# A two-layer hybrid encoder step: the projection's token-major half dealt out between hgrn's steps, hgrn's state chain split from its products, inverse roots by Sqrt and reciprocal

**Profile.** How to read it: one execution, slowest core, us unless ns; L and a number is a source line. 1 busy time by engine, 2 the same in 40 slices (tenths; PEclk the granted TensorE clock), 3 DMA queues, 4 the chain that set the end, 5 groups by cost and what they waited for, 6 DMA issues and landing times. The chain is left out here.

```text
span 4183.2 us, 39678 instructions
## 1 busy us (share of the span) xinstructions
PE 2403.0 (57%) x12928; PEld 1511.2 (36%) x12928; DVE 2463.6 (59%) x6129; ACT 767.6 (18%) x1962; POOL 2422.9 (58%) x2180
## 2 busy tenths in 40 slices
PE   7657692166574892764667891565566771013344
PEld 5546472154352550543543550443333440000011
DVE  3254449985766138977766148876665147864400
ACT  2231312211212104122222113112212112000000
POOL 0000014686776566876666466776677557777776
PEclk9768696587686896886887995786777985556678
DMA  4100137898898999987888899998899998999999
GB/s 144 38 4 3 36 128 281 266 376 337 322 342 333 367 409 337 358 315 269 288 315 307 330 405 342 339 379 326 314 373 377 389 350 307 369 398 409 408 409 381
DMA packets 356416, 1273.62 MB, mean 304 GB/s; under 512 B 44698, under 2 KB 51930, under 8 KB 351476
## 3 DMA queue, kind: packets, MB, share of 16 engines
q0 software_dynamic: 313344, 1140.99, 72.6%
q1 hardware_dynamic: 40564, 114.89, 7.3%
q10 hardware_dynamic: 2304, 15.21, 0.9%
HBM read 1265.84 MB, written 4.31 MB: 304 GB/s over the span
## 5 line engine op out<-in xcount | busy, mean ns | idle before, releaser
L2501 POOL DMA_INDIRECT slots<-in_peer_expert_u,table x1088 | 1309.0, 1203 | 1176.8 <-DVE table L1909 613.4
L1998 DVE SCALAR_TENSOR_TENSOR slots<-slots,xe 128x1024 f32<-128x1024 f32 x1088 | 1294.4, 1223 | 418.3 <-DMA slots<-in_peer_expert_u,table 339.9
L2501 POOL DMA_INDIRECT slots<-in_peer_expert_v,table x1088 | 1113.8, 1024 | 568.6 <-issue 293.6
L1187 PE MATMUL ps<-slots,band 128*32 128x512 f32 x4352 | 716.5, 790 | 734.3 <-DMA slots<-in_peer_expert_v,table 675.3
L1187 PEld LDWEIGHTS ps<-slots,band 128*32 128x32 f32 x4352 | 157.9, 132 | 1139.5 <-issue 1119.8
L713 PE MATMUL ps<-region_h,region_w 128*128 128x288 f32 (+1 forms) x1024 | 281.8, 434 | 95.9 <-ACTq L2123 56.2
L713 PEld LDWEIGHTS ps<-region_h,region_w 128*128 128x128 f32 x1024 | 211.6, 212 | 165.1 <-issue 104.6
L1155 PE MATMUL ps<-region_h,region_w 128*128 128x288 f32 (+1 forms) x1024 | 255.7, 404 | 0.1
L732 PE MATMUL ps<-arena,region_h 128*128 128x256 f32 (+5 forms) x1120 | 228.5, 359 | 19.4 <-DMA arena<-in_w_in 13.6
L1155 PEld LDWEIGHTS ps<-region_h,region_w 128*128 128x128 f32 x1024 | 192.3, 193 | 80.6 <-issue 44.2
L732 PEld LDWEIGHTS ps<-arena,region_h 128*128 128x128 f32 (+1 forms) x1120 | 180.4, 182 | 76.2 <-issue 28.4
(11 more groups left out here) (378 smaller groups left out, 3443.5 us busy)
## 6 DMA issues: line engine op xcount, KB each, us to landing
region_w<-in_w_in SPq DMA_DIRECT2D x64, 512.0 KB, 6.9
region_w<-in_peer_w_query SPq DMA_DIRECT2D x64, 512.0 KB, 20.1
slots<-in_peer_expert_u,table POOLq DMA_INDIRECT x1088, 6.5
slots<-in_peer_expert_v,table POOLq DMA_INDIRECT x1088, 6.9
arena<-in_w_in ACTq DMA_DIRECT2D x12, 1024.0 KB, 8.1
arena<-in_w_out SPq DMA_DIRECT2D x12, 1024.0 KB, 10.4
arena<-in_w_in SPq DMA_DIRECT2D x8, 1024.0 KB, 15.1
region_h<-in_w_out SPq DMA_DIRECT2D x4, 1024.0 KB, 8.4
```

Source lines behind the costliest of these rows:

```text
L1187: mm = nc.tensor.matmul(ps[32 * j:32 * j + 32, 6 + half_, :], window(m % BAND, row), ring[places.slot((1, m))][:, half_ * 512:(half_ + 1) ...
L1998: V.scalar_tensor_tensor(rows, rows, 1.0, xe[:, u, :], ALU.mult, ALU.mult, accum_out=own).then_inc(x_.u_free, 1)
L2501: G.indirect_dma_start(ring[slot], None, rows, bass.IndirectOffsetOnAxis(ap=numbers, axis=0)).then_inc(loaded[slot], 16)
```

**Starting point.**

- time, median of 3: 4197.2 us (4195.04 to 4218.51)
- profiled execution: time, span: 4185.04 us, 4183.2 us
- mean granted TensorE clock: 0.764 of full speed
- busy: TensorE, VectorE, ScalarE, GpSimd: 57%, 59%, 18%, 58%
- read from HBM: 1265.84 MB, 304 GB/s over the span
- of it by the gathers' queue: 1140.99 MB
- end of the projection (tail transposes, L742), by stage: 165.9, 1000.9, 1839.4, 2845.4 us

**Reference program.**

```python
def trunk_layer(x, ...):
    h = rms_norm(x, p['norm_mix'])
    (a_qkv, a_z, a_beta, a_alpha, b_f, b_i, b_q, b_g, c_qa, c_kva, c_kpe) = split(h @ p['w_in'])
    ...                                      # gdn
    zf = b_f                                 # hgrn, 4 heads of 64
    log_f = logaddexp(log(lb), log1p(-lb) + log_sigmoid(zf))
    k_b = (1.0 - lb) * sigmoid(-zf)
    q_b = silu(b_q)
    o_b, new_hgrn = hgrn2_chunked(q_b, k_b, b_i, log_f, hgrn_s0)
    o_b = rms_norm(o_b, p['hgrn_norm']) * silu(b_g)
    ...                                      # mla
    x = x + concat(o_a, o_b, o_c) @ p['w_out']
    x = x + peer(rms_norm(x, p['norm_ffn']), ...)   # gathers expert_u[eidx], expert_v[eidx]

def hgrn2_chunked(...):                      # chunks of 64 tokens
    def step(S, inp):
        b = cumsum(lf)
        attn = einsum('bhtd,bhtsd,bhsd->bhts', q_i, exp(b_t - b_s) below the diagonal, k_i)
        o = attn @ v_i + (q_i * exp(b)) @ S
        S = exp(b_last) * S + (k_i * exp(b_last - b)).T @ v_i
        return S, o

def rms_norm(x, g): return x * rsqrt(mean(x*x) + EPS) * g
```

**Change tried.**

- project and hgrn become one phase with no meeting between them. The token-major chunks (in the order v, g, z, z, c, c, beta/alpha) are no longer made in one go: TensorE makes 5 (g = 0) or 4 (g = 1) of the 21 or 14 units, then level 0, then one or two units before each of the levels 1 to 6, and the rest between the steps of the state chain. hgrn's tiles move to memory that does not overlap the projection's.
- ScalarE evacuates the units as plain copies; Silu is applied later, in one instruction over the gates g and in one over z.
- The products k^T v of a tile's chunks are made when the tile is opened, ahead of the chain; the chain itself has only the read q S and the update of S. The masked products are kept in SBUF. The sample tile's empty second chunk is dropped from hgrn's and gdn's chains (5 chunks in place of 6).
- Inverse roots were Ln and Exp on ScalarE; they are now Sqrt on ScalarE and reciprocal on VectorE, in the norms, hgrn, gdn and mla.
- One meeting fewer at the stage's end; semaphores are cleared by SyncE inside phases. Column loads wait for the bank's semaphore, not for one that TensorE raised after it. The interleaving tables are changed.

```diff
-TM_CHUNKS = [(W_Z, 256, T_Z, True), (W_Z + 256, 256, T_Z + 256, True), (W_BI, 256, T_V, False), (W_BG, 256, T_G, True),
+TM_CHUNKS = [(W_BI, 256, T_V), (W_BG, 256, T_G), (W_Z, 256, T_Z), (W_Z + 256, 256, T_Z + 256),
...
-BEGINS = [dict(project=0, hgrn=135, gdn=235, mla=404, out=544, route=594, end=760),
-          dict(project=0, hgrn=125, gdn=205, mla=320, out=385, route=425, end=580)]
+BEGINS = [dict(project=0, levels=88, gdn=195, mla=364, out=504, route=554, end=720),
+          dict(project=0, levels=88, gdn=165, mla=280, out=345, route=385, end=540)]
-MARKS = [dict(project=0, hgrn=185, gdn=315, mla=498, out=628, route=678, end=920),
-         dict(project=0, hgrn=205, gdn=310, mla=473, out=568, route=618, end=858)]
+MARKS = [dict(project=0, levels=112, gdn=260, mla=443, out=573, route=623, end=865),
+         dict(project=0, levels=130, gdn=262, mla=425, out=520, route=570, end=810)]
...
+        def units_before(g, lv):
+            return FIRST_UNITS[g] + (lv if g else (3 * lv + 1) // 2)
...
 # project_tensor
-            for k, (_, m, _, _) in enumerate(TM_CHUNKS + [(W_BA, 8, 0, False)]):
-                ...
-                    for c in range(KC):
-                        mm = nc.tensor.matmul(ps[0:R, 2 + b % 4, 0:m], hT[:, c, u * P:u * P + R], w[:, c, :], start=(c == 0), stop=(c == KC - 1))
 # hgrn_tensor
+            for b in range(units_before(g, 0)):
+                token_major(b)
+            pe.wait_ge(p.tail_ready, 1)
+            level(0)
+            for lv in range(1, 7):
+                for b in range(units_before(g, lv - 1), units_before(g, lv)):
+                    token_major(b)
+                level(lv)
+            ...
+            pe.wait_ge(q.decayed, 1)
+            open_tile(0)
+            token_major(units_before(g, 6) + 1)
+            open_tile(1)
+            read_state(0)
+            token_major(units_before(g, 6) + 2)
+            read_state(1)
+            for b in range(units_before(g, 6) + 3, units):
+                token_major(b)
+            if n == 3:
+                open_tile(2)
+                read_state(2)
 # one step of the chain
-                for c in range(2):
-                    pe.wait_ge(q.s_ready, 2 * k + c + 1)
-                    (q S) x2; pe.wait_ge(q.kd_ready, k + 1); (k^T v) x2
+            def read_state(k):
+                for c in chunks_of(g, k):
+                    pe.wait_ge(q.s_ready, CHUNKS[g].index((k, c)) + 1)
+                    (q S) x2
 # hgrn_scalar
-                inv_root(a, sr[:, 0:4], ss[:, 0:4], C, q.a_done, done, q.ors)
+            A_.activation(tm[:, 0:n, T_G:T_G + 256], tm[:, 0:n, T_G:T_G + 256], ACT.Silu).then_inc(q.g_ready, 1)
+            A_.activation(tm[:, 0:n, T_Z:T_Z + 512], tm[:, 0:n, T_Z:T_Z + 512], ACT.Silu).then_inc(q.a_done, done.up())
+                root(sr[:, 4 * k:4 * k + 4], ss[:, 4 * k:4 * k + 4], C).then_inc(q.ors, 1)
 # scalar: the roots
-            A_.activation(dst, src, ACT.Ln, bias=eps[0:dst.shape[0], :], scale=1.0 / m).then_inc(done_sem, done.up())
-            a.wait_ge(done_sem, done.n)
-            A_.activation(dst, dst, ACT.Exp, scale=-0.5).then_inc(last, 1)
+            return A_.activation(dst, src, ACT.Sqrt, bias=eps[0:dst.shape[0], :], scale=1.0 / m)
```

More of the change, by code:

```diff
@@ L51 @@
 STAGES = [(l, g) for l in range(DEPTH) for g in range(2)]
+CHUNKS = [[(k, c) for k, t in enumerate(ORDER[g]) for c in range(1 if HALVES[g][t] == 4 else 2)] for g in range(2)]
+LAST_OF_STREAM = [0, 3]
 MT = 3
@@ L312, in build @@
         gsum = piece(EH)
-        pools = [[ctx.enter_context(nc.semaphore(f"phase{b}_{k}")) for k in range(50)] for b in range(2)]
+        pools = [[ctx.enter_context(nc.semaphore(f"phase{b}_{k}")) for k in range(count)] for b, count in enumerate((31, 36, 50))]
         def named(b, text, first=0):
@@ L559, in hgrn_loads @@
         def hgrn_loads(sp, l, g):
-            q = hgrn
+            p, q, n = project, hgrn, len(HALVES[g])
             if g == 0:
@@ L565, in hgrn_loads @@
                                  i.state_hgrn[l, 0, h]).then_inc(q.init_ready, 16)
+            for k in range(2, len(TM_CHUNKS)):
+                sp.wait_ge(p.tm_bank, n * (k - 1))
+                load_chunk(sp, p.wtm_ready[k % 2], l, k)
             dst = (o.s_hgrn, o.p_hgrn)[g]
@@ L650, in _ @@
                 project_loads(sp, l, g, e)
-                e.until(begins["hgrn"])
-                meet(sp, 0)
+                e.until(begins["levels"])
                 hgrn_loads(sp, l, g)
                 e.until(begins["gdn"])
-                meet(sp, 1)
+                meet(sp)
                 gdn_loads(sp, l, g)
                 e.until(begins["mla"])
-                meet(sp, 0)
+                meet(sp)
                 mla_loads(sp, l, g)
                 e.until(begins["out"])
-                meet(sp, 1)
+                meet(sp)
                 out_loads(sp, l)
@@ L704, in project_tensor, with turn_tails @@
             pe.wait_ge(early_w, 6 * 16 * (s + 1))
+            def turn_tails():
+                pe.wait_ge(q.tails_in, NJ)
+                if g == 0:
+                    pe.wait_ge(q.wh_ready, 1)
+                for j in range(NJ):
+                    mm = nc.tensor.transpose(ps[0:6, 2 + j // 4, j % 4 * P:j % 4 * P + P], tails[:, j, :], ident)
+                mm.then_inc(q.tail_bank, 1)
             for j in range(16):
@@ L738, in project_tensor, with chunks_of, out_rows @@
[L738 to L743, removed]
+                if j == 13:
+                    turn_tails()
+        def chunks_of(g, k):
+            return [c for k_, c in CHUNKS[g] if k_ == k]
+        def out_rows(g, k):
+            return slice(0, C * len(chunks_of(g, k)))
@@ L745, in hgrn_tensor, with chunks_to, token_major, level @@
+        def chunks_to(g, k):
+            return sum(k_ <= k for k_, _ in CHUNKS[g])
         def hgrn_tensor(pe, g, e):
-            q = hgrn
+            p, q = project, hgrn
             n, B, E, QE, KE, zf, qh = hgrn_tiles(g)
-            now = BEGINS[g]["hgrn"]
-            e.until(now + 12)
-            for lv in range(7):
+            hT = hT_of(g)
+            chunks = TM_CHUNKS + [(W_BA, 8, T_BA)]
+            units = n * len(chunks)
+            def token_major(b):
+                k, u = divmod(b, n)
+                m, R = chunks[k][1], height(HALVES[g][u])
+                if 2 <= k < len(TM_CHUNKS):
+                    pe.wait_ge(p.wtm_ready[k % 2], 16 * (k // 2))
+                if b < 2:
+                    pe.wait_ge(p.col_read, 15 + b)
+                if b >= 2:
+                    pe.wait_ge(p.tm_read, b - 1)
+                w = (wtm[k % 2][:, 0:KC * m] if k < len(TM_CHUNKS) else wba).rearrange("p (c n) -> p c n", c=KC)
+                for c in range(KC):
+                    mm = nc.tensor.matmul(tm_place(b, m)[0:R], hT[:, c, u * P:u * P + R], w[:, c, :], start=(c == 0), stop=(c == KC - 1))
+                mm.then_inc(p.tm_bank, 1)
+            def level(lv):
@@ L788, in hgrn_tensor @@
+                mm.then_inc(q.ds_bank, 1)
+            def read_state(k):
+                u = ORDER[g][k]
+                for c in chunks_of(g, k):
+                    pe.wait_ge(q.s_ready, CHUNKS[g].index((k, c)) + 1)
+                    for r in range(2):
+                        mm = nc.tensor.matmul(o_place(k)[half(c), r * P:(r + 1) * P], qe[:, r, u * P + c * C:u * P + c * C + C],
                                               hs[:, r, :], start=False, stop=True, skip_group_check=True)
@@ L789, in hgrn_tensor @@
                     mm.then_inc(q.o_bank, 1)
-                    pe.wait_ge(q.kd_ready, k + 1)
-                    for r in range(2):
-                        mm = nc.tensor.matmul(ps[:, 3 + c, r * P:(r + 1) * P], kdt[half(c), k % 2, r * P:(r + 1) * P],
-                                              tm[half(c), u, T_V + r * P:T_V + (r + 1) * P], start=True, stop=True)
-                    mm.then_inc(q.ds_bank, 1)
-                    e.until(now + 62 + 12 * k + 6 * c)
+                    e.until(level_at(g, 7) + 6 + 3 * CHUNKS[g].index((k, c)))
@@ new lines, in hgrn_tensor @@
+            e.until(level_at(g, 7))
+            pe.wait_ge(q.decayed, 1)
[8 more added lines that the diff above has]
+            if n == 3:
+                pe.wait_ge(p.tm_read, units)
+                open_tile(2)
+                read_state(2)
@@ L1067, in mla_tensor @@
                     weigh(k - 1)
-                e.until(now + 4 * k + 4)
+                e.until(now + HEAD[g] * (k + 1))
             if g == 0:
@@ L1078, in mla_tensor @@
             weigh(7)
-            e.until(now + 36)
+            e.until(now + HEAD[g] * 9)
             if g == 1:
@@ L1200, in _ @@
                 project_tensor(pe, s, g, e)
-                e.until(begins["hgrn"])
-                meet(pe)
+                e.until(begins["levels"])
                 hgrn_tensor(pe, g, e)
@@ L1281, in project_vector @@
                 e.until(30 + 4 * j)
-            e.until(88)
-            for k in range(12):
```

(104 more changed lines are left out.)

256 lines of the change are left out of this document (126 added, 130 removed).

**Effect.** The kernel now needs 3.8% less time.

The changed kernel takes 4039.19 us (median of 10, 4023.8 to 4059.85) against 4196.67 us for the kernel before (median of 10): ratio 0.9617, 95% interval 0.9591 to 0.9643, 158 us faster.

The account below looks back on a forecast made before the run. Bound in turn by the first stage's chain of waits, later by mixers and gathers sharing engines, at the end by transfers. Savings 60 + 25 + 45 + 25 = 155 us, less some 15, 140: 4057 us, range 3990 to 4130.

Parts of the forecast that it names:

- the merging with the shorter state chain: All stages: units cover the softplus steps and levels, then a five-chunk state chain; 155 us, less some 15, gives 140.
- The first stage: First level near 118 us, six rounds 51, state chain about 35, gdn near 207: 60 us earlier.
- The roots and the dropped chunk: Shorter roots and gdn's dropped chunk give a few us more; added reciprocals take about as much back.
- The later stages: Stages two to four, where mixers and gathers share the engines: savings of 25, 45 and 25 us expected.
- tables that fit worse: Some 15 us taken off the 155 us sum for interleaving tables fitting worse somewhere.
- The step that failed: Third stage, hgrn to gdn: 279 GB/s, 1.85 us a gather, far from the transfers' limit, so 45 of some 60 us.
- The end is bound by the transfers: Program's end: 365 gathers in 483 us, 1.32 us each, at 401 GB/s; the change does not touch it.
- The transfers' part in the later stages: Second and fourth stages: denser gathers, 350 GB/s, transfers 0.93 busy; a shorter mixer meets transfers and GpSimd, 25 us each.
- The strongest way to the other side: Units delay levels, gathers wait; later stages grow 30 us each, the first gains 60: about 4227 us; slower 0.04.

**Why the prediction was right on the total and wrong on its parts.**

**The main cause.** The largest part of the 158 us, 80 of them, is that the token-major products of the projection now fill TensorE's waits in hgrn. With this alone undone (all units made before hgrn's levels, the old interleaving tables) the kernel took 4119.1 us, 80 us more than the changed kernel's 4039.2. Of the tables one, MARKS, was put back alone, and the time stayed (4034.5 us); BEGINS was not. In the first stage TensorE idled 61.0 us between the last column and gdn's first product; after the change it idled 14.6, and 50.4 with the merging undone. A second part comes with it: kept busy, TensorE was granted a clock of 0.91 in place of 0.72 (0.71 with the merging undone) in that stretch, and a level's 24 products took 1.98 us in place of 3.06. The clock's two levels are 1.2 and 2.4 GHz; what fell away are idle stretches of 23.4 us before the first level and 2.6 to 2.8 us between levels.

**The total.** Predicted were 4057 us (3990 to 4130), measured 4039.2. The direction and the sum were right; the parts were not, and that the errors nearly cancelled is luck. The prediction let the merging with the shorter state chain give nearly everything, 140 us, and roots and the rest nothing. The merging gave 80, of them 45 in the first stage; what was put at nothing, the roots and the dropped chunk, gave 36 to 47.

**The first stage: right mechanism, too small.** The prediction had the first level near 118 us, gdn near 207 and 60 us saved. They came at 112.3 and 200.5, and the second stage starts 77.5 us earlier (820 to 742). Of these, 67 are gained up to gdn and 9 in gdn itself, for which the prediction had a few us that the reciprocals would take back; with roots and chunk as before, gdn took 162.8 us again in place of 154.0. Nothing of the 77.5 is lost, since no gather runs there and the first gather moved with it, from 613.8 to 535.8 us.

**The roots and the dropped chunk: a mis-sized term.** The prediction let them give a few us and the added reciprocals take about as much back. With Ln and Exp put back for the roots alone the kernel took 4061.6 us, 22 more; with the sample tile's second chunk back as well 4086.4, 47 more (36 by the ratios). The likely reason is the table loads of ScalarE: with Ln and Exp the program had 121 loads of 1.283 us, with Sqrt 83, 49 us less, though the loads were not varied by themselves. The Trainium skill, ScalarE: Activation LUTs, section "What ACT_TABLE_LOAD costs", gives a load as about 1283 ns, which this trace shows for each one, and 2.66 us for a whole switch with its drain; here the load alone is seen (one of 1.28 us from 96.21 us, the next activation at 97.50), and the measurement decides.

**The later stages: the sum near, its reasons not.** The prediction took 25, 45 and 25 us for stages 2 to 4 and 15 off for tables that fit worse, 80 together. In the traces they gave 18, 11 and 20, though the merged phase itself was 49, 39 and 49 us shorter; by the medians, if the first stage's 78 hold in every execution, about 80. But with the merging alone undone the three stages were only 11 us longer than in the changed kernel, so that 38 of the traces' 49 us come from the other edits. The step that failed is to read one phase's spare bandwidth as the stage's spare time: the third stage was given most, since one stretch of it had 1.85 us a gather at 279 GB/s. That stretch held hgrn and the start of gdn, while the fourth stage's, with which it was compared, also held the end of the projection, and none of the second was shown. The gathers of a stage are a fixed number (in the second 526 before and 525 after), dealt out over its phases by a table. 25 of them left the merged phase of stage 2, and the next two phases grew by 31 us. With the old table MARKS in the changed kernel 177 gathers sat in that phase in place of 154, the merged phases were only 16, 21 and 18 us shorter than before the change, the stages 23, 26 and 20, and the time was the same, 4034.5 us. So most of what the merged phase seemed to save and the next phases to lose was the table's shift. This also answers the 15 us that were taken off for tables that fit worse: MARKS was neutral. In the third stage GpSimd still waited 137 us for slots that TensorE's sums had to free (140 before); what holds that back was not isolated.

**"The end is bound by the transfers": wrong.** The reason was a pace of 1.32 us a gather at 401 GB/s. With a quarter of the bytes the pace at the end was 1.31 us at 103 GB/s. GpSimd sets it: at full size it was 352.60 us busy for 364 gathers, 0.97 us each, and 0.30 us of issue lay between two of them, 1.27 us, and it waited for freed slots for only 12.6 of the 483 us. The transfers are close behind, at a DMA share of 1.01: a faster GpSimd alone would not have gained much either (an argument, not run). The Trainium skill, DMA: Bandwidth & Descriptors, section "SWDGE vs HWDGE vs iDMA", says that GpSimd computes a descriptor pair for each operation before an engine moves bytes; GpSimd's total of 2461 us at 4 KB a row and 2483 us at 1 KB agrees with that.

**The transfers' part in the later stages: small, and not settled.** With a quarter of the bytes the kernel before gained 140 us and the changed one 161 by the medians; by the ratios, which compare on one chip, 147 and 160. The distance between the two kernels grew from 158 to 185 us (161 to 174 by the ratios), and the ratios' intervals (some 20 and 11 us either way) do not rule out that it did not grow at all. In the profiles 86 of the 121 us by which the merged phases shortened were kept up to the last route with a quarter of the bytes, against 49 of 137 at full size. So dense transfers probably take a part of the gain, but the runs do not prove it. From the first gather on the larger part of the time is GpSimd's own, 3081 of 3521 us (busy and issue), 3116 of 3342 with small rows. The strongest way to the other side, units that delay the levels and starve the gathers by 30 us a stage, did not occur: GpSimd's waits for slots freed by VectorE fell from 177.2 to 95.3 us, and for those freed by TensorE from 353.5 to 328.3.

**What stays open.** Of the 158 us, 80 are the merging, 36 to 47 roots and chunk; the other 31 to 42, the split chain, the column loads' waits and the meetings, were not run by themselves, nor was the new BEGINS. Where the merging's gain beyond the first stage's 45 us lies is open: the medians leave 35 us for the later stages, the traces 11. Between 12 and 25 us for the chunk the runs do not decide. Why a gather costs GpSimd 0.94 us at the median but 1.25 in the merged phase of stage 2 (193.14 us for 154) was not tested; the bytes are not the reason, as it was 1.26 with a quarter of them (188.39 us for 150).

**What to carry to other kernels.**

Where a phase of one engine's bulk work is followed by a phase of short dependent steps, deal the bulk out between the steps; it fills the waits and, here, kept TensorE's granted clock up for the steps as well. In a kernel that interleaves two streams of work, count the second stream's items for each phase before crediting a saving, and compare whole stages under the same table: what a shorter phase no longer carries, the next ones do. Before a stretch is called bound by bandwidth, compare its pace with the issuing engine's time for one transfer.

**What the hardware showed that was not expected.**

- An indirect gather of 128 rows kept its pace of 1.31 us at 1 KB a row (103 GB/s) as at 4 KB (1.33 us, 400 GB/s): at 4 KB the issue limit of GpSimd and the transfers' 400 GB/s, at a DMA share of 1.01, lie almost on each other.
- The granted clock of a stretch rose from 0.72 to 0.91 by reordering, and TensorE's busy time fell from 109.0 to 91.4 us. With the merging undone it was 103.6 us for 576 products at a clock of 0.71 (before 596 products, after 574), so that about 12 of the 17.6 us go with the clock and 5 with the dropped products.
- A switch of ScalarE's tables took 1.28 us and the next activation began 0.01 us later (the load from 96.21 us, the activation at 97.50).
